# Two normalizations spread under the samples' attention values, and half of the samples' memory keys read between the query tiles

## What was changed

Two parts of the middle of the program are reordered.

First, the sigmoid of the S5 gate moves ahead, into the self-attention's loop. The samples' values are computed two samples in turns (their results lie in different 32-row strips) instead of one after the other. The squares of both normalizations are added on VectorE down to one tile, so that TensorE sums each with one matmul instead of eight, and this is put among the samples' values. The samples' eight columns of the attention part get their sum, root and scaling apart, at the end. The first two output tiles begin with their S5 half (eight of 16 matmuls) before the attention half is normalized.

Second, the ring's order becomes query tiles 0 to 7, then query tile 8, key tile 0, query tile 9, key tile 1 and so on, then key tiles 8 to 15; the key tiles are ordered so that the first eight hold heads 0 and 1 of all samples. TensorE uses one key tile after each of the query tiles 8 to 15. The other eight are read in the cross-attention's first four units; the samples' softmax moves up into units 4 to 6, and the last two of the prompt's value products go among the samples' value tiles.

```diff
-            elif seg == "dk":
+            elif seg == "xq":
+                tiles_before["mk"] = tiles
+                order = [("xq", j) for j in range(8)] + [x for j in range(8) for x in (("xq", 8 + j), ("mk", j))]
+                order += [("mk", j) for j in range(8, 16)]
+                query_order = order
+            elif seg in ("dk", "mk"):
-            stream("xq", tiles_of(A["w_xq"]))
-            stream("mk", lambda j: A["mem_k"].rearrange("b c p n -> (b c) p n")[bass.ds(j, 1)].rearrange("a p n -> (a p) n"))
+            mem_k = A["mem_k"].rearrange("b c p n -> (b c) p n")
+            for seg, j in query_order:
+                free(sp, pos[seg, j])
+                s = pos[seg, j] % 4
+                src = tiles_of(A["w_xq"])(j) if seg == "xq" else tiles_of(mem_k)(j % 8 * 2 + j // 8)
+                sp.dma_start(ring[:, s * D:(s + 1) * D], src).then_inc(S(f"full{s}"), 16)
...
             act.activation(PTN, bank[4][0:TS, P:3 * P], ACT.Copy).then_inc(S("dec_act"), 1)
-            act.activation(GLU_RAW, GLU_RAW, ACT.Sigmoid).then_inc(S("glu_s"), 1)
             act.wait_ge(S("o_ssm"), 1)
-            act_norm(act, "ssm", Y[:, 8:16, :], GLU, 8, 1024, bk=2)
+            for k in range(2):
+                act.activation(GLU[:, 4 * k:4 * k + 4, :], Y[:, 8 + 4 * k:12 + 4 * k, :], ACT.Square).then_inc(S("ssm_sq"), 1)
+            act.wait_ge(S("att_o"), UNITS // 2)
+            for k in range(2):
+                act.activation(SQA[:, 4 * k:4 * k + 4, :], Y[:, 4 * k:4 * k + 4, 0:TP], ACT.Square).then_inc(S("att_sq"), 1)
+            act.wait_ge(S("ssm_sum"), 1)
+            act.activation(rst[:, 0:NT], bank[2][:, 0:NT], ACT.Sqrt, bias=cc("eps"), scale=1.0 / 1024).then_inc(S("ssm_rms"), 1)
+            act.wait_ge(S("att_sum"), 1)
+            act.activation(RA[0], bank[7][:, 0:TP], ACT.Sqrt, bias=cc("eps"), scale=1.0 / 1024).then_inc(S("att_rms"), 1)
             act.wait_ge(S("dec_pe"), 6)
...
+            act.wait_ge(S("dec_out"), 2)
+            act.activation(SQO, Y[:, 0:8, TP:NT], ACT.Square).then_inc(S("att_sq"), 1)
+            act.wait_ge(S("att_sum"), 2)
+            act.activation(RO[0], bank[3][:, 0:TS], ACT.Sqrt, bias=cc("eps"), scale=1.0 / 1024).then_inc(S("att_rms"), 1)
...
+            ssm, att = Counted(dve, S("ssm_x")), Counted(dve, S("att_x"))
+            dve.wait_ge(S("ssm_sq"), 2)
+            for n in (4, 2, 1):
+                if n < 4:
+                    ssm.wait()
+                ssm(dve.tensor_tensor(GLU[:, 0:n, :], GLU[:, 0:n, :], GLU[:, n:2 * n, :], ALU.add))
...
+            dve.wait_ge(S("ssm_rms"), 1)
+            ssm(dve.reciprocal(rst[:, NT:2 * NT], rst[:, 0:NT]))
+            ssm.wait()
+            for k in range(8):
+                ssm(dve.scalar_tensor_tensor(out=Y[:, 8 + k, :], in0=Y[:, 8 + k, :], scalar=gain[:, G_SSM + k:G_SSM + k + 1],
+                                             in1=rst[:, NT:2 * NT], op0=ALU.mult, op1=ALU.mult))
...
+            own = Y[:, 0:8, TP:NT]
+            dve.wait_ge(S("att_rms"), 2)
+            att(dve.reciprocal(RO[1], RO[0]))
+            att.wait()
+            att(dve.tensor_tensor(own, own, RO[1].unsqueeze(1).to_broadcast([P, 8, TS]), ALU.mult))
+            att.wait()
+            att(dve.tensor_tensor(own, own, gain[:, G_ATT:G_ATT + 8].unsqueeze(2).to_broadcast([P, 8, TS]), ALU.mult))
+
         def pe_sample_values(pe):
...
-            for b in range(TS):
-                s = arrived(pe, "dv", b // 2)
...
-                if b % 2:
-                    mm.then_inc(S("dv_used"), 1)
-            pe_norm(pe, "ssm", GLU, 8, bk=2)
+            for n in range(2):
+                slots = [arrived(pe, "dv", 2 * n + k) for k in range(2)]
+                for odd in range(2):
+                    for m in range(5):
+                        for k in range(2):
+                            b = 4 * n + 2 * k + odd
+                            rows, c = slice(32 * (b // 2), 32 * (b // 2) + 32), odd * 32
+                            at = slots[k] * D + odd * 1024 + m * 256
+                            if m < 4:
+                                w, v = PZ[:, m, b // 2, c:c + 32], ring[:, at:at + 256]
+                            else:
+                                w, v = PZC[:, b // 2, c:c + 32], CVS[:, b * 256:(b + 1) * 256]
+                            mm = pe.matmul(bank[5][rows, 0:256], lhsT=w, rhs=v, start=False, stop=(m == 4),
+                                           tile_position=(0, rows.start), skip_group_check=True)
+                mm.then_inc(S("dv_used"), 2)
+                if n == 0:
+                    pe.wait_ge(S("ssm_x"), 3)
+                    pe.matmul(bank[2][:, 0:NT], lhsT=cc("ones"), rhs=GLU[:, 0, :], start=True, stop=True).then_inc(S("ssm_sum"), 1)
+            pe.wait_ge(S("att_x"), 3)
+            pe.matmul(bank[7][:, 0:TP], lhsT=cc("ones"), rhs=SQA[:, 0, :], start=True, stop=True).then_inc(S("att_sum"), 1)
+
+        SSM_DONE, ATT_DONE = 12, 15
+
+        def pe_out(pe):
+
+            base = tiles_before["out"]
+
+            def part(n, lo, hi):
+                s = arrived(pe, "out", n)
+                for t in range(lo, hi):
+                    mm = pe.matmul(bank[n % 4][:, 0:NT], lhsT=R[:, s, t, :], rhs=Y[:, t, :],
+                                   start=(t == (8 if n < 2 else 0)), stop=(t == (7 if n < 2 else KT - 1)))
+                return mm
+
+            pe.wait_ge(S("evac"), base)
+            pe.wait_ge(S("ssm_x"), SSM_DONE)
+            part(0, 8, KT)
             pe.wait_ge(S("dec_own"), 3)
             pe.transpose(bank[6][:, 0:P], OY, ident).then_inc(S("dec_pe"), 1)
+            part(1, 8, KT)
+            pe.wait_ge(S("att_sq"), 3)
+            for k in range(8):
+                mm = pe.matmul(bank[3][:, 0:TS], lhsT=cc("ones"), rhs=SQO[:, k, :], start=(k == 0), stop=(k == 7))
+            mm.then_inc(S("att_sum"), 1)
+            pe.wait_ge(S("att_x"), ATT_DONE)
+            for n in range(2):
+                part(n, 0, 8).then_inc(S("tile"), 1)
+            for n in range(2, 4):
+                part(n, 0, KT).then_inc(S("tile"), 1)
...
+
+        def pe_sample_keys(pe, j):
+
+            b, half = j % 8, j // 8
+            if j % 8 == 0:
+                pe.wait_ge(S("qx"), 4 + 2 * half)
+            s = arrived(pe, "mk", j)
+            for hh in range(2):
+                for d in range(4):
+                    t = 4 * hh + d
+                    mm = pe.matmul(bank[3][32 * d:32 * d + 32, 0:MEM], lhsT=QX[half][:, t, 32 * b:32 * b + 32],
+                                   rhs=ring[:, s * D + t * 256:s * D + (t + 1) * 256],
+                                   start=(j == 0 and hh == 0), stop=(j == 15 and hh == 1), tile_position=(0, 32 * d))
+            mm.then_inc(S("mk_used"), 1)
+
+        def pe_xq(pe):
+
+            base = tiles_before["xq"]
+            pe.wait_ge(S("evac"), base)
+            for n in range(16):
+                s = arrived(pe, "xq", n)
+                if n >= 4:
+                    pe.wait_ge(S("evac"), base + n - 3)
+                for t in range(KT):
+                    if n == 0:
+                        pe.wait_ge(S("x_x"), t + 2)
+                    mm = pe.matmul(bank[4 + n % 4][:, 0:NT], lhsT=R[:, s, t, :], rhs=X[:, t, :],
+                                   start=(t == 0), stop=(t == KT - 1))
+                mm.then_inc(S("tile"), 1)
+                if n >= 8:
+                    pe_sample_keys(pe, n - 8)
...
             scores(0)
-            for u in range(8):
-                if u < 7:
-                    scores(u + 1)
-                sample_keys(2 * u)
-                sample_keys(2 * u + 1)
+            for u in range(6):
+                scores(u + 1)
+                if u < 4:
+                    pe_sample_keys(pe, 8 + 2 * u)
+                    pe_sample_keys(pe, 9 + 2 * u)
                 if u >= 3 and u % 2:
                     values(u // 2 - 1)
+                turn(u)
+                if u == 4:
+                    pe.wait_ge(S("xs_k"), 1)
+                    pe.matmul(bank[3][0:32, 0:MEM], lhsT=cc("sum4"), rhs=XK, start=True, stop=True).then_inc(S("xs_sum"), 1)
+            scores(7)
...
+            turn(6)
             pe.wait_ge(S("xs_act"), 5)
+            sample_values(0, 4)
+            values(2)
+            turn(7)
+            sample_values(4, 8)
+            values(3)
+            sample_values(8, 16)
+            pe.wait_ge(S("x_e"), 8)
...
-            dve.wait_ge(S("evac"), tiles_before["xo"])
             dve.wait_ge(S("qx"), 2)
             for h in range(XH):
+                if h % 2 == 0:
+                    dve.wait_ge(S("evac"), tiles_before["xq"] + 8 + 4 * h)
                 dve.tensor_copy(QX[h // 2][:, 4 * (h % 2):4 * (h % 2) + 4, h::36], XQ[:, 4 * h:4 * h + 4, TP:NT])\
                     .then_inc(S("qx"), 1)
...
+                if u == 5:
+                    own = Counted(dve, S("xs_dve"))
+                    dve.wait_ge(S("xs_sum"), 1)
...
+                if u == 4:
```

(116 more changed lines are left out.)

## What the kernel has to compute

```python
def rms_norm(x, g):
    x32 = x.astype(F32)
    y = x32 * lax.rsqrt(jnp.mean(x32 * x32, axis=-1, keepdims=True) + EPS) * g.astype(F32)
...
    o = jnp.concatenate([rms_norm(o_a, lp['g_attn_out']), rms_norm(o_s, lp['g_ssm_out'])], axis=-1)
    return o @ lp['w_out']
...
def cross_attn(hn, mk, mv, lp):
    bsz, T = hn.shape[:2]
    q = (hn @ lp['w_xq']).reshape(bsz, T, X_HEADS, X_HEAD_DIM)
    s = jnp.einsum('bthd,bmhd->bhtm', q, mk).astype(F32) * (X_HEAD_DIM ** -0.5)
    p = jax.nn.softmax(s, axis=-1)
    o = jnp.einsum('bhtm,bmhd->bthd', p.astype(mv.dtype), mv).reshape(bsz, T, D_MODEL)
    return o @ lp['w_xo']
```

## The kernel as it stood

| | before |
|---|---|
| time, median of 3 executions | 2513.93 us (2513.88 to 2514.85) |
| the profiled execution: its own time | 2513.48 us |
| its span in the profile | 2511.6 us |
| TensorE busy | 2073.6 us, 83% |
| VectorE busy | 1235.5 us, 49% |
| ScalarE busy | 324.2 us, 13% |
| DMA moved | 758.01 MB, mean 302 GB/s |
| chain that ended last, by engine | PE 46%, DMA 42%, DVE 5%, issue 4% |
| 770 to 776 us, end of the output product and normalization | TensorE busy 1.42 of 6.0 us |
| 776 to 893.5 us, query product | TensorE busy 116.79 of 117.5 us, DMA share 0.41, 141 GB/s |
| 893.5 to 983.5 us, cross-attention up to w_xo | keys and values of the samples stream |
| 983.5 to 1102 us, product with w_xo | TensorE busy 116.24 of 118.5 us |

### Profiler output for the unedited kernel

The page is one execution under the profiler, slowest core; times in us unless marked ns, Lnnn a source line. Parts: engine busy times, 40 slices in busy tenths (PEclk is TensorE's granted clock), DMA queues, the critical chain, the costliest instruction groups (busy, mean ns, idle before and its releaser), DMA issues.

```text
span 2511.6 us, 23547 instructions
## 1 busy us (share of the span) xinstructions
PE 2073.6 (83%) x7943; PEld 1279.9 (51%) x7943; DVE 1235.5 (49%) x2259; ACT 324.2 (13%) x806; POOL 950.4 (38%) x1050
## 2 busy tenths in 40 slices
PE   8999999988999997999747777777777777777776
PEld 6887787855687863888512222222222322222222
DVE  5102887676311020136885564654656556555445
ACT  1000212245100010020101111011010110101101
POOL 2002888355000000002574354544544544444453
PEclk9999999999999997999879999999999999999999
DMA  9344333253344487438999999999999999999996
GB/s 360 134 150 149 121 116 135 106 202 102 133 151 138 149 310 309 149 119 353 373 396 424 424 424 425 424 425 424 424 424 424 424 425 424 422 424 425 424 425 282
DMA packets 107292, 758.01 MB, mean 302 GB/s; under 512 B 12952, under 2 KB 12984, under 8 KB 17800
## 3 DMA queue, kind: packets, MB, share of 16 engines
q0 software_dynamic: 82720, 582.35, 56.3%
q1 hardware_dynamic: 24496, 174.71, 19.0%
HBM read 748.72 MB, written 12.48 MB: 303 GB/s over the span
## 4 chain that ended last, share of the span: by engine, by line
PE 46%; DMA 42%; DVE 5%; issue 4%; POOL 2%; ACT 1%; POOLq 0%; SPq 0%; DVEq 0%; ACTq 0%
DMA sb_m_t<-in_peer_v,sb_z_t 20%; PE bank L342 16%; DMA sb_mk_t<-in_peer_v,sb_z_t 15%; PE bank L2173 8%; PE bank L331 5%; PE bank L693 4%; PE bank L686 4%; DMA sb_mk_t<-in_peer_u,sb_z_t 3%; DMA sb_ring<-in_w_z 1%; DMA sb_ring<-in_mem_v 1%; POOL sb_ring L2022 1%; PE bank L1132 1%; POOL sb_m_t L2022 1%; DMA sb_ring<-in_mem_k 1%; DMA sb_ring<-in_peer_v,sb_z_t 1%
## 5 line engine op out<-in xcount | busy, mean ns | idle before, releaser
L2173 PE MATMUL bank<-sb_ring,sb_con 128*128 128x512 f32 x976 | 458.0, 614 | 197.3 <-DMA sb_ring<-in_peer_v,sb_z_t 196.0
L2173 PEld LDWEIGHTS bank<-sb_ring,sb_con 128*128 128x128 f32 x976 | 179.0, 193 | 475.2 <-issue 262.9
L2137 DVE SCALAR_TENSOR_TENSOR sb_ring<-sb_ring,sb_y_t 128x2048 f32<-128x2048 f32 x108 | 246.9, 2291 | 181.0 <-DMA sb_ring<-in_peer_u,sb_z_t 179.2
L2173 PE MATMUL bank<-sb_mk_t,sb_con 128*128 128x512 f32 x488 | 225.3, 604 | 76.2 <-DMA sb_mk_t<-in_peer_v,sb_z_t 76.2
L2173 PE MATMUL bank<-sb_m_t,sb_con 128*128 128x512 f32 x488 | 227.0, 608 | 70.5 <-DMA sb_m_t<-in_peer_v,sb_z_t 70.5
L2159 ACT ACTIVATE sb_con<-sb_con,sb_h_t 128x128 f32<-128x128 f32 x240 | 95.0, 401 | 1062.4 <-PE bank L2173 989.3
L342 PE MATMUL bank<-sb_x_t,sb_ring 128*128 128x264 f32 x1024 | 228.2, 386 | 0.0
L2022 POOL DMA_INDIRECT sb_ring<-in_peer_v,sb_z_t x132 | 145.1, 1099 | 217.7 <-PE bank L2173 191.8
L342 PEld LDWEIGHTS bank<-sb_x_t,sb_ring 128*128 128x128 f32 x1024 | 194.6, 190 | 33.3
L2173 PEld LDWEIGHTS bank<-sb_mk_t,sb_con 128*128 128x128 f32 x488 | 87.8, 189 | 213.6 <-ACT sb_con L2159 102.6
L2173 PEld LDWEIGHTS bank<-sb_m_t,sb_con 128*128 128x128 f32 x488 | 88.3, 191 | 209.1 <-issue 102.2
(11 more groups left out here) (447 smaller groups left out, 2721.1 us busy)
## 6 DMA issues: line engine op xcount, KB each, us to landing
sb_ring<-in_w_z SPq DMA_DIRECT2D x28, 1024.0 KB, 5.0
sb_ring<-in_w_xk SPq DMA_DIRECT2D x16, 1024.0 KB, 4.9
sb_ring<-in_w_xv SPq DMA_DIRECT2D x16, 1024.0 KB, 5.4
sb_ring<-in_w_out SPq DMA_DIRECT2D x16, 1024.0 KB, 4.8
sb_ring<-in_w_xq SPq DMA_DIRECT2D x16, 1024.0 KB, 4.9
sb_ring<-in_mem_k SPq DMA_DIRECT2D x16, 1024.0 KB, 7.6
sb_ring<-in_mem_v SPq DMA_DIRECT2D x16, 1024.0 KB, 8.4
sb_ring<-in_w_xo SPq DMA_DIRECT2D x16, 1024.0 KB, 4.9
```

The lines of the kernel that those rows point to most:

```text
L2137: dve.scalar_tensor_tensor(out=SLOT[k], in0=SLOT[k], scalar=1.0, in1=XN[blk], op0=ALU.mult, op1=ALU.mult, accum_out=ACTV[:, bass.ds(i * 4 ...
L2173: mm = pe.matmul(bank[b0 + q][:, :], lhsT=DIAG[j], rhs=SLOT[k][:, q * 512:(q + 1) * 512], start=start, stop=stop)
```

## Expected

The prediction took a serial chain to bound the normalizations and TensorE's work the cross-attention before the samples' values. 13 us saved there plus 8 us net (16 sooner, 8 longer query product) gave -21 us: 2493 us, range 2484 to 2503.

## On the chip

The edit saved 0.93% of the run time.

The changed kernel took 2490.32 us (median of three executions, 2485.73 to 2493.70) against 2513.93 us before: ratio 0.9907, 95% interval 0.989 to 0.9924. The profiled execution took 2485.73 us and its span is 2483.9 us.

The account below looks back on a forecast made before the run.

Parts of the forecast that it names:

- The normalizations: Between the samples' values and the output product: overlap and values in turns start the output product 13 us sooner, net.
- the sigmoid in the attention loop: In ScalarE's attention loop: the moved sigmoid and a serial end for the samples' columns cost about 3 us.
- The query product: In the query product, bound by TensorE: the key tiles put there lengthen it by 8 us.
- the strongest counter-case: Query product stalls, say 3 us on eight tiles, and sigmoid cancels the norms' gain: about 2522 us; chance of slower 0.03.
- Its other half: In the attention loop: the sigmoid delays the attention's end as much as the normalizations gain; part of the 2522 us case.
- The cross-attention: Before the samples' values: eight key tiles and two value products leave TensorE's work, so values start about 16 us sooner.
- The two value products: In the cross-attention: two products of 3.72 us each leave the stretch before the samples' values, part of the 16 us.
- the stream's pace: At the samples' value tiles: the stream sets the pace (DMA share 0.96), so the stretch of 38.5 us stays.
- the sum: Over the whole kernel: -13 us from the normalizations and -8 us net from the key reordering give -21 us, 2493 us.

## Afterwards

### Why the prediction was right

The forecast was 2493 us with a range of 2484 to 2503; the kernel took 2490.32 us against 2513.93 us, and later, on another occasion, 2497.20 against 2512.19 us. The main cause of the gain is that two serial stretches got shorter, each without help from the other: the samples' values with the normalizations up to the output product, and the cross-attention up to the samples' value tiles. The first part of the change alone took 2501.32 us against 2512.89 us and starts the query product 12.8 us sooner in its trace. The second alone took 2504.94 us and shortens the way from the query product to the end of the w_xo product by 10.5 us.

- **The normalizations, 13 us forecast: 13.3 us between the first two traces, less in a later one.** In these two traces the terms came out near their prices. The samples' values in two strips by turns fell from 20.2 to 11.4 us. With the samples one after the other again, but all else changed, they took 20.9 us and the kernel 2504.47 us; from the first value matmul to the query product it was then 152.2 us, against 138.3 us in turns and 155.4 us before. So the order of these matmuls carries most of this part, and in that run spreading the normalizations gained little without it (4.4 of the 13.9 us came behind the values, in part from a half tile at a granted clock of 0.79). From the last of these matmuls to the output product's main part it is now 14.4 us, of which two half tiles fill 7.2, against 15.5 us before: 8.3 us. The values start 3.8 us later, at 624.61 instead of 620.81 us, where 3 us were forecast for the sigmoid in the attention loop. The sum is -8.9 - 8.3 + 3.8 = -13.4 us. That the total met 13 us so well is partly luck: from the last exponential of the samples' weights to their values the traces have 15.6, 15.6 and 14.1 us without the moved sigmoid, and with it 19.2 to 19.3 us three times but 21.5 us twice, so its cost is 3.6 to 7.4 us, by the pair of traces that is taken. In the later trace of the changed kernel, its longest execution there (2500.79 us), the query product starts at 770.68 us; in a trace of the same chip that is the kernel before up to that point, at 775.05 us. Of 13 us only 4.4 are left there, and 3.6 us of the loss lie ahead of the sigmoid, where the programs are alike. The Trainium skill, TensorEngine Tiling (Array Packing), Key Properties, says that different tiles of the array can load weights and multiply in parallel. The trace agrees: sixteen instructions over two strips in 1.92 us, eight in one strip in 1.91 us.
- **The query product, 8 us longer forecast: 8.7 us.** Eight key tiles of 1.07 us each went in, and no query tile waited for its two loads: TensorE is busy for 126.09 of 126.10 us, with the DMA share up from 0.41 to 0.53. So the stall of 3 us on each of eight tiles, which the strongest counter-case named, did not come. Its other half, a sigmoid that takes back what the normalizations gain, came in part (3.6 to 7.4 us, as above). Its 2522 us counts the 24 us of stalls in place of the 8 us of key work; with both it would be 2530 us.
- **The cross-attention, 16 us shorter forecast: 17.3 us, but the step behind it was wrong.** I read TensorE's 47.89 busy of 51.50 us as the limit and let its work leave. With half of the key matmuls left out of the kernel before and every load kept, the stretch did not shrink at all (53.5 against 51.1 us, 49.9 without two slowed value products; 2513.71 against 2512.19 us): waits for key tiles grew from 2.2 to 6.9 us and the last key tile was used 41.7 instead of 40.4 us after the first score matmul. So the arrival of the key tiles was a second limit just beside TensorE's work. How much of it is the DMA's rate and how much the ring, whose loads wait for TensorE to use a tile, was not separated: in that run a value product slowed to 6.32 us held the loads up too. The change moved both: of the eight tiles their matmuls and also their loads went into the query product, where the DMA had room (its share there rose from 0.41 to 0.53). No run moved the one without the other. The last key tile is now used 18.3 us after the first score matmul (889.0 to 907.3) instead of 40.4 us (893.5 to 933.9). Of these 22.1 us, 4.7 went back, since three of the prompt's score units now lie between the last key tile and the first value tile, beside two value products as before. That leaves 17.3 us; that the forecast, which counted only the matmuls that leave (8 us of keys and 7.4 us of value products), came so near is partly luck, since it left the arrival of the key tiles out.
- **The two value products.** Put ahead of the value tiles again, in the kernel otherwise changed, they cost 8.9 us there and nothing came back behind them (the value tiles' stretch was 38.6 instead of 37.3 us); the kernel took 2503.83 us, 9.1 us less than the kernel before on that chip. So once the keys were out of the way, TensorE's order did set the start of the value tiles. The value tiles' own stretch stayed near 38 us (37.3 after, 38.9 before), at the stream's pace, as forecast.
- **What the sum left out.** The first w_xo tiles gained 1.4 us (118.5 to 117.1 us): TensorE now does the two value products between the value tiles, and the granted clock there is 0.91 instead of 0.68. With the two products put ahead of these tiles again it was 0.69, and the w_xo product took 118.7 us; in the later trace of the changed kernel it was 0.78, and the gain was gone (118.5 us). The expert stage was 2.9 us shorter in the first profiled execution, but 1409.9 and 1408.5 us long in the kernels with one part alone, 1408.5 us in the changed kernel's later one and 1408.4 us in the kernel before with half of its key matmuls, against 1409.6 before: within this scatter no gain shows.

What stays open is the size to a few microseconds. The changed kernel's eight executions lie between 2485.73 and 2500.79 us, those of the kernel before on the same two occasions between 2510.32 and 2517.30 us, and the gain of the medians was 23.6 us once and 15.0 us once. Of the executions of the first part alone, the longest (2511.54 us) had a mean granted clock of 0.964 and the shortest two (2499.31 and 2499.38 us) 0.972 and 0.973, the next (2499.70 us) 0.969. The clock goes along with the scatter, loosely, but no run here held it fixed.

### What to carry to other kernels

An engine that is busy for 93% of a stretch need not be its only limit: look at when the last tile of the stream lands as well. Here a tile's load and its work were moved together into a stretch with room for both, and that paid. Small matmuls that fill only a strip of the array are worth issuing in turns over several strips before anything is hidden under them. When work is moved from a serial end into a loop, look for the engine that the loop then waits for: here one activation function with its table loads took back 3.6 us or more.

### What the runs showed of the hardware

The sigmoid between two exponentials cost ScalarE 4.57 us (605.42 to 609.99 us): two table loads of 1.28 us, 1.96 us of work and about 0.05 us of gaps. The Trainium skill, ScalarE: Activation LUTs, What ACT_TABLE_LOAD costs, puts a switch at about 2.66 us, a drain of 1.38 us included; in this trace a switch shows 1.28 us and no such drain, and the measurement decides.

TensorE's granted clock made a part of a microsecond-sized gain uncertain. After a wait of 4.07 us, which goes back over VectorE to the sigmoid, four instructions took 1.11 us that take 0.66 us elsewhere in the same loop. In the other profiled execution of the same kernel, 40 us around this had a granted clock of 0.70 instead of 0.83, and the first sixteen value instructions took 3.61 instead of 1.92 us. I had not expected the changed kernel to scatter more than the one before: its eight executions spread over 15.1 us, the 41 of the kernel before over 8.4 us (2508.88 to 2517.30). On one chip ten executions of the first part alone spread over 12.2 us, ten of the second part alone over 7.2 us, and six of the changed kernel with the samples in series over 3.8 us; where the scatter comes from no run shows.
